# The last pair of experts of a hybrid encoder layer gets its own end: row-half matmuls that add onto sums in PSUM, layer norm from PSUM, last weights in six transfers

## The edit

The last pair leaves the loop and is written out. Its first expert's results are scattered during the gate and up work of the second and added to `y_acc`. The sums then go into PSUM by a matmul with the identity (`start_tile`), tile by tile: tiles 0, 1, 2 and half of tile 3 before the last expert's down product is complete, the other half after. The second expert's scatter adds onto them in PSUM by matmuls over 64 partitions each, since the down product keeps its column halves on the two halves of the partitions (`last_scatter`). Layer norm reads the sums from PSUM: VectorE takes the statistics of tiles 0 and 2, ScalarE those of 1 and 3, GpSimd one pass with the gain. The last two chunks of weights come in two and four transfers in place of one and two.

```diff
-STAT_TILES, SCALED_TILES = 3, 2
 MIX = 3 + 8
+LAST = PAIRS - 1
+TILE_BANKS = (3, 0, 1, 2)
+SUM_TILES = (1, 3)
+LAST_PARTS = {CPP - 2: 2, CPP - 1: 4}
+STORE_ORDER = (0, 2, 1, 3)
...
+        last_scat = [scat, yt[:, 3072:3584].rearrange("p (t n) -> p t n", t=TT)]
+        last_hidT = [hidT, work[:, 0:512].rearrange("p (s n) -> p s n", s=4)]
+        last_y = [ye[:, 512 * e:512 * e + 512] for e in range(2)]
...
-        bank = [ctx.enter_context(nc.psum_tensor(f"bank{n}", [P, 512], F32)) for n in range(8)]
+        two = [ctx.enter_context(nc.psum_tensor(f"bank{n}", [P, 2, 512], F32)) for n in range(4)]
+        bank = [two[n // 2][:, n % 2, :] for n in range(8)]
...
-            with sp.Fori(1, PAIRS) as i:
+            with sp.Fori(1, LAST) as i:
                 for j in range(CPP):
                     sp.wait_ge(exp_used, i * CPP + (j - SLOTS + 1))
                     load_exp(j, i, first=False)
-            for t in (0, 2, 1, 3):
-                if t < SCALED_TILES:
-                    sp.wait_ge(shifted, t + 1)
-                else:
-                    sp.wait_ge(normed, 2 * TT + t - SCALED_TILES + 1)
+            for j in range(CPP):
+                sp.wait_ge(exp_used, LAST * CPP + (j - SLOTS + 1))
+                if j not in LAST_PARTS:
+                    load_exp(j, LAST, first=False)
+                    continue
+                rows = 4 // LAST_PARTS[j]
+                for n, landed in enumerate(last_in[j]):
+                    sp.dma_start(exp_chunk(j, False)[:, rows * n:rows * n + rows],
+                                 exp_src(LAST, j)[:, rows * n:rows * n + rows]).then_inc(landed, 16)
+            for n, t in enumerate(STORE_ORDER):
+                sp.wait_ge(normed, 2 * TT + n + 1)
                 sp.dma_start(out[0, P * t:P * t + P, :], y_acc[:, t, :]).then_inc(stored, 16)
             sp.wait_ge(stored, 16 * TT)
...
+                    pool.wait_ge(summed, 3 * SUM_TILES.index(t) + 3)
+                    nc.gpsimd.tensor_scalar(last_var(t), row_sq(t), 1.0 / D, EPS, ALU.mult, ALU.add).then_inc(var_summed, 1)
+                    pool.wait_ge(var_summed, SUM_TILES.index(t) + 1)
+                else:
+                    pool.wait_ge(var_ready, 2 * TT + t // 2 + 1)
+                nc.gpsimd.tensor_tensor(rstd(t), last_var(t), neg_half, ALU.pow).then_inc(last_rstd[t], 1)
 
             for g in POOL_GROUPS:
...
+            pool.wait_ge(exp_used, EXTRA + 1)
+            for a in range(2):
+                nc.gpsimd.tensor_scalar(y_acc[:, 2 * a:2 * a + 2, :], res[:, 2 * a:2 * a + 2, :], ALPHA, None,
+                                        ALU.mult).then_inc(y_started, 1)
+            last_inverse_std(0)
+            last_inverse_std(2)
+            last_inverse_std(1)
+            pool.wait_ge(scaled, 1)
+            y = y_acc[:, SUM_TILES[0], :]
+            nc.gpsimd.tensor_tensor(y, y, ln[:, 0, :], ALU.mult).then_inc(gained_pool, 1)
+            last_inverse_std(3)
 
         @block.scalar
...
+            def experts(i, last=False):
                 for e in range(2):
                     for g in range(2):
                         act.wait_ge(exp_used, i * CPP + (CPE * e + 4 * g + 3))
                         nc.scalar.activation(silu[g], bank[2 * g][:, :], ACT.Silu).then_inc(silu_done, 1)
                     for g in range(2):
                         act.wait_ge(hid_turned, i * 4 + (2 * e + g + 1))
-                        nc.scalar.activation(hidT, bank[4][:, :].rearrange("p (s n) -> p s n", s=4), ACT.Copy)\
+                        nc.scalar.activation(last_hidT[g] if last and e else hidT, bank[4][:, :].rearrange("p (s n) -> p s n", s=4), ACT.Copy)\
                             .then_inc(hidT_kept, 1)
                     act.wait_ge(exp_used, i * CPP + CPE * (e + 1))
+                    if last:
+                        nc.scalar.activation(last_y[e], bank[5][:, :], ACT.Copy).then_inc(last_ye, 1)
+                        continue
                     for n in range(2):
                         nc.scalar.activation(ye[64 * e:64 * e + 64, 512 * n:512 * n + 512],
                                              bank[5][64 * n:64 * n + 64, :], ACT.Copy).then_inc(ye_kept, 1)
 
-            for t in range(STAT_TILES):
-                act.wait_ge(mix_kept, PAIRS * MIX + 1 - 2 * (TT - 1 - t))
-                if t:
-                    act.wait_ge(summed, 3 * t)
-                nc.scalar.activation(junk, y_acc[:, t, :], ACT.Copy, accum_out=row_sum).then_inc(summed, 1)
-                act.wait_ge(summed, 3 * t + 1)
-                nc.scalar.activation(minus_mean(t), row_sum, ACT.Copy, scale=-1.0 / D).then_inc(summed, 1)
-                act.wait_ge(summed, 3 * t + 2)
-                nc.scalar.activation(junk, y_acc[:, t, :], ACT.Square, bias=minus_mean(t), accum_out=row_sq(t))\
-                    .then_inc(summed, 1)
-            for t in range(SCALED_TILES):
-                act.wait_ge(gained, 2 * TT + t + 1)
-                act.wait_ge(rstd_ready, 2 * TT + t + 1)
-                nc.scalar.activation(y_acc[:, t, :], y_acc[:, t, :], ACT.Copy, scale=rstd(t)).then_inc(scaled, 1)
+            with act.Fori(0, LAST) as i:
+                experts(i)
+            experts(LAST, last=True)
+
+            for n, t in enumerate(SUM_TILES):
+                act.wait_ge(tile_done, t + 1)
+                if n:
+                    act.wait_ge(summed, 3 * n)
+                nc.scalar.activation(junk, tile_psum(t), ACT.Copy, scale=-1.0 / D, accum_out=minus_mean(t)).then_inc(summed, 1)
+                act.wait_ge(summed, 3 * n + 1)
+                nc.scalar.activation(junk, tile_psum(t), ACT.Square, bias=minus_mean(t), accum_out=row_sq(t))\
+                    .then_inc(summed, 2)
+                if n == 0:
+                    nc.scalar.activation(y_acc[:, t, :], tile_psum(t), ACT.Identity, bias=minus_mean(t)).then_inc(centred, 1)
+                    act.wait_ge(centred, 1)
+                    act.wait_ge(last_rstd[t], 1)
+                    nc.scalar.activation(y_acc[:, t, :], y_acc[:, t, :], ACT.Copy, scale=rstd(t)).then_inc(scaled, 1)
...
-            def pair(i, first):
+            def turn_scat(e):
+                pe.wait_ge(picked, PAIRS + e)
+                for t in range(TT):
+                    mm = nc.tensor.transpose(pv[e][:, P * t:P * t + P], pick_g[:, t].rearrange("p e n -> p (e n)"), ident)
+                mm.then_inc(scat_turned, 1)
+
+            def last_scatter(e, t, to, start):
+                for n in range(2):
+                    h = slice(64 * n, 64 * n + 64)
+                    mm = nc.tensor.matmul(to[n], last_scat[e][h, t, :], last_y[e][h, :], start=start, stop=True)
+                return mm
+
+            def start_tile(t, halves=(0, 1)):
+
+                for n in halves:
+                    nc.tensor.matmul(two[TILE_BANKS[t]][:, n, :], ident, y_acc[:, t, 512 * n:512 * n + 512],
+                                     start=True, stop=False)
+
+            def last_down():
+
+
+                done = 4 * LAST + 2
+
+                def turn_hid(g):
+                    pe.wait_ge(hid_ready, done + g + 1)
+                    for s in range(4):
+                        mm = nc.tensor.transpose(bank[4][:, P * s:P * s + P], hid[g][:, P * s:P * s + P], ident)
+                    mm.then_inc(hid_turned, 1)
+
+                def down(g, c):
+                    j = CPE + 8 + 2 * g + c
+                    for s in range(4):
+                        if j in LAST_PARTS:
+                            if s % (4 // LAST_PARTS[j]) == 0:
+                                pe.wait_ge(last_in[j][s * LAST_PARTS[j] // 4], 16)
+                        elif s == 0:
+                            expert_in(LAST, j, False)
+                        for n in range(2):
+                            mm = nc.tensor.matmul(bank[5][64 * n:64 * n + 64, :], last_hidT[g][:, s, 64 * c:64 * c + 64],
+                                                  exp_rhs(j, False, s, n), start=(g, c, s) == (0, 0, 0),
+                                                  stop=(g, c, s) == (1, 1, 3))
+                    mm.then_inc(exp_used, 1)
+
+                turn_hid(0)
+                start_tile(1)
+                pe.wait_ge(hidT_kept, done + 1)
+                down(0, 0)
+                turn_hid(1)
+                start_tile(2)
+                down(0, 1)
+                pe.wait_ge(hidT_kept, done + 2)
+                down(1, 0)
+                down(1, 1)
+                start_tile(3, (0,))
+                pe.wait_ge(last_ye, 2)
+                for t in range(TT):
+                    if t == TT - 1:
+                        start_tile(t, (1,))
+                    last_scatter(1, t, [bank[2 * TILE_BANKS[t] + n] for n in range(2)], start=False).then_inc(tile_done, 1)
+
+            def pair(i, first=False, last=False):
                 pe.wait_ge(half_picked, i + 1)
 
                 pe.wait_ge(mix_kept, i * MIX + 1)
...
```

(111 more changed lines are left out.)

1 line of the change is left out of this document (removed).

## The program it belongs to

```python
affinity = jax.nn.softmax(x @ w_router, axis=-1)               # 512 tokens, 16 experts
gates, idx = lax.top_k(jnp.swapaxes(affinity, 1, 2), 64)       # each expert takes 64 tokens
xe = x[idx]                                                    # 64 x 1024 per expert
hid = silu(xe @ w_gate) * (xe @ w_up)                          # w_gate, w_up: 1024 x 2048
ye = (hid @ w_down) * gates                                    # w_down: 2048 x 1024
moe = scatter_add(idx, ye)                                     # back to 512 x 1024
out = layer_norm(ALPHA * x + moe, ln3_g, ln3_b)
```

## The kernel as it stood

| what | value |
|---|---|
| median of three runs | 1303.69 us (1301.98 to 1304.78) |
| the profiled execution | 1302.29 us, its span 1300.5 us |
| TensorE (PE) busy | 1153.3 us, 89% of the span |
| VectorE (DVE), ScalarE (ACT), GpSimd (POOL) busy | 266.0, 187.7, 122.8 us |
| DMA rate in most slices of the expert part | 426 to 429 GB/s |
| last of the 40 slices | DMA 2 tenths busy, 109 GB/s; VectorE 5, ScalarE 3, GpSimd 3 tenths |

### Profiler output for the unedited kernel

The page is one execution under the profiler, slowest core; times in us unless marked ns, Lnnn a source line. Parts: engine busy times, 40 slices in busy tenths (PEclk is TensorE's granted clock), DMA queues, the critical chain, the costliest instruction groups (busy, mean ns, idle before and its releaser), DMA issues.

```text
span 1300.5 us, 13530 instructions
## 1 busy us (share of the span) xinstructions
PE 1153.3 (89%) x5616; PEld 579.1 (45%) x5616; DVE 266.0 (20%) x462; ACT 187.7 (14%) x345; POOL 122.8 (9%) x60
## 2 busy tenths in 40 slices
PE   6999998999689999989979988997898899789874
PEld 4786776898553343334324322432432243234221
DVE  3012286646620020020002001100200020020005
ACT  2223435033100000010000001000000000010003
POOL 3412233430003000000000000000000000000003
PEclk9999999999689999999999999999999999999998
DMA  7713114065749999999999999999999999999992
GB/s 265 261 65 130 66 65 162 1 236 249 285 150 426 427 429 428 427 427 428 428 426 429 428 429 427 429 428 428 428 428 427 428 428 428 429 427 429 429 426 109
DMA packets 37309, 442.18 MB, mean 340 GB/s; under 512 B 6432, under 2 KB 6560, under 8 KB 10016
## 3 DMA queue, kind: packets, MB, share of 16 engines
q1 hardware_dynamic: 33216, 434.13, 79.7%
q10 hardware_dynamic: 4064, 7.64, 1.7%
HBM read 439.65 MB, written 2.10 MB: 340 GB/s over the span
## 4 chain that ended last, share of the span: by engine, by line
PE 70%; DMA 17%; DVE 6%; ACT 3%; issue 1%; POOL 1%; ACTq 1%; POOLq 0%; SPq 0%; DVEq 0%
PE bank L926 25%; DMA ring<-in_w_exp 16%; PE bank L948 16%; PE bank L885 5%; PE bank L958 4%; PE bank L651 2%; PE bank L631 2%; PE bank L644 2%; PE bank L648 2%; ACT yt L593 1%; PE bank L935 1%; PE bank L623 1%; PE bank L760 1%; PE bank L762 1%; PE bank L761 1%
## 5 line engine op out<-in xcount | busy, mean ns | idle before, releaser
L926 PE MATMUL bank<-ring,yt 128*64 128x512 f32 x2048 | 452.5, 595 | 43.0 <-DMA ring<-in_w_exp 43.0
L926 PEld LDWEIGHTS bank<-ring,yt 128*64 128x64 f32 x2048 | 142.9, 137 | 335.0 <-issue 256.7
L948 PE MATMUL bank<-ring,yt 128*64 128x512 f32 x992 | 221.0, 595 | 29.5 <-ACT yt L593 22.6
L948 PEld LDWEIGHTS bank<-ring,yt 128*64 128x64 f32 x992 | 72.0, 137 | 158.6 <-issue 121.5
L1214 DVE TENSOR_TENSOR work<-bank,work 128x512 f32<-128x512 f32 x32 | 22.1, 692 | 444.5 <-PE bank L926 444.5
L590 ACT ACTIVATE work<-bank 128x512 f32<-128x512 f32 x32 | 19.1, 597 | 550.2 <-PE bank L926 550.2
L384 POOL TENSOR_SCALAR stat<-stat 128x1 f32<-128x1 f32 x3 | 1.7, 554 | 866.7 <-ACT work L608 866.7
L1220 DVE TENSOR_TENSOR xT<-bank,xT 128x512 f32<-128x512 f32 x64 | 44.2, 691 | 165.4 <-PE bank L958 165.4
L885 PE MATMUL bank<-yt,res 128*128 128x128 f32 x512 | 63.2, 283 | 13.3 <-DVE yt L1200 13.3
L885 PEld LDWEIGHTS bank<-yt,res 128*128 128x128 f32 x512 | 60.2, 197 | 25.6 <-DVE xT L1220 17.7
L377 POOL TENSOR_TENSOR piece<-ring,piece 128x1024 fp32r<-128x1024 f32 x24 | 57.8, 2410 | 137.9 <-ACT piece L441 137.9
(11 more groups left out here) (152 smaller groups left out, 939.5 us busy)
## 6 DMA issues: line engine op xcount, KB each, us to landing
ring<-in_w_exp SPq DMA_DIRECT2D x182, 2048.0 KB, 29.8
ring<-in_dense SPq DMA_DIRECT2D x11, 2048.0 KB, 7.9
ring<-in_w_exp SPq DMA_DIRECT2D x16, 1024.0 KB, 32.9
ring<-in_x_turned SPq DMA_DIRECT2D x4, 512.0 KB, 7.0
ring<-in_dense SPq DMA_DIRECT2D x4, 512.0 KB, 9.5
res<-in_na_bias ACTq DMA_DIRECT2D x1, 2048.0 KB, 9.3
res<-in_x SPq DMA_DIRECT2D x1, 2048.0 KB, 7.8
xT<-in_w_exp SPq DMA_DIRECT2D x1, 2048.0 KB, 7.7
```

Of the source, the lines that this page charges most:

```text
L926: mm = nc.tensor.matmul(bank[2 * g + n % 2][64 * c:64 * c + 64, :], xeT[:, kk, 64 * e:64 * e + 64], exp_rhs(j, first, k, c), start=kk == 0 ...
L948: mm = nc.tensor.matmul(bank[5][64 * n:64 * n + 64, :], hidT[:, s, 64 * c:64 * c + 64], exp_rhs(j, first, s, n), start=(g, c, s) == (0, 0, ...
```

## Forecast, written ahead of the run

Expert weights set the pace, then a serial tail carried by VectorE: weight matmuls end at 1276.5, first tile 1278.3, last pass 1292.4 against 1297.45, 5 us less, final store perhaps 0.3 slower: 1298.8 us, range 1295.5 to 1301.3.

## Timing with the edit

The kernel needs nearly the same time, 0.33% less.

The changed kernel takes 1299.03 us (median of six runs, 1297.40 to 1300.52) against 1303.29 us for the kernel before, measured anew beside it. The ratio is 0.9967, with a 95% interval of 0.9954 to 0.9979: 4.3 us faster, and 0.2 us from the forecast 1298.8. One execution of the kernel with only the division of layer norm changed took 5035.64 us and is left out of that kernel's ratio.

The account below looks back on a forecast made before the run.

Parts of the forecast that it names:

- the end of a tail that VectorE carries: After the weights a serial tail: first tile at 1278.3 us, then VectorE's layer norm sets the end, last pass at 1292.4.
- The stream of weights does not get shorter: Last chunks of weights: their bytes stay; six smaller transfers could release matmuls sooner, but TensorE also gets fillers.
- The last weight matmul ends 1.2 us later than before: TensorE at the stream's end: four matmuls with the identity, 3.4 us, partly hidden, move the last weight matmul to 1276.5 us.
- Row halves overlap, 0.9 us a tile: Last scatter on TensorE: row-half matmuls overlap as 64-column ones do, 0.9 us a tile; first tile 1278.3, last 1281.8 us.
- Tiles 0 and 2 take 4.3 us each on VectorE: Layer norm: each needs statistics 1.27, small instructions about 0.4 and two passes of 1.28 us, with gaps; through at 1287.1.
- one pass is slowed by GpSimd's, 1.4 us: Layer norm: GpSimd's one remaining pass of 2.8 us slows a VectorE pass beside it, adding 1.4 us.
- three more passes of 1.3: End of layer norm on VectorE: three passes of 1.3 us end at 1292.4, where the last pass before ended at 1297.45.
- The final store is perhaps 0.3 us slower: End of the kernel: the final store stays, perhaps 0.3 us slower behind the store just ahead of it.
- the sum: VectorE's layer norm: 4.3 us each for two tiles to 1287.1, 1.4 for slowing, three passes of 1.3, ending at 1292.4.
- The way to the other side, 1304 us: Tail gives back all 5 us: row halves apart, TensorE a chunk behind, every VectorE pass slowed; chance of slower 0.03.

## Review

### Why the prediction was right, and where its steps were off

The kernel went from 1303.29 to 1299.03 us because VectorE is free for layer norm 2.2 us after the last weight matmul and no longer 9.2 us after it. The additions of the last scatter, eight of 0.69 us that took turns with TensorE's matmuls, are gone from behind the weights: the first expert's half is added earlier, and the second's is added in PSUM. VectorE's run from there to the end of its last pass is 0.7 us longer than before (13.6 us against 12.9). The tail, from the last weight matmul to the end, went from 25.2 to 19.0 us, and the weights end 1.9 us later, so 4.3 us remain. Four kernels show which part does it; the right column also has the last pair written out and the six transfers, which act before the weights end:

| tail us (median us) | additions by VectorE in SBUF | sums in PSUM |
|---|---|---|
| old division of layer norm | 25.2 (1303.29) | 21.8 (1301.42) |
| new division of layer norm | 27.3 (1305.02) | 19.0 (1299.03) |

The sums in PSUM alone give 3.4 us of tail: ScalarE's first statistics, with which the old division begins, come 1.3 us sooner, and the chain from there to the last pass takes 16.6 us and not 18.6. The new division alone costs 2.1 us: it gives VectorE more passes, 15.0 us of them and not 12.9, and VectorE still begins 9.2 us after the weights. On top of the sums in PSUM the new division gives 2.8 us. Between the two kernels with the new division lie 8.3 us: 7.0 by VectorE's earlier start and 1.4 by a shorter run of passes (13.6 us against 15.0), less 0.1 in the last store. How much of this the earlier addition of the first expert would give without the addition in PSUM was not run.

The prediction had this mechanism, the end of a tail that VectorE carries. That its time came within 0.2 us is in part luck: it forecast a gain of 4.9 us from 1303.69, the gain was 4.3, and the kernel before came out at 1303.29 when it was timed again.

Step by step:

- The stream of weights does not get shorter, and smaller transfers help only as far as the extra matmuls leave room. Right: with the last weights in one transfer and two halves again, the stretch from the last gate and up chunk to the last weight matmul stayed at 22.31 us. Without the four matmuls with the identity that fill tiles 1 and 2 (their sums then lack that part) it was 20.84 us.
- The last weight matmul ends 1.2 us later than before, as four extra matmuls of 0.86 us are only partly hidden. It was 1.9 us. The sign was right, but the account was not: the four took 3.8 us (two rows of 1.88), and yet TensorE's stretch grew by only 0.4 us; 1.5 us came from weights that landed later, which the prediction did not have. At two of the four instruction transfers of 16 KB in the last pair the landings moved from 4.9 us apart to 5.5 and 6.0 us. With the pair written out and nothing else changed the four transfers are there too, and the landings move by 0.7 us; with the loop kept they are absent and the gaps stay 4.9 us. The Trainium skill, "Runtime: NRT & Kernel Launch", section "Instruction fetch mechanics", says that an engine's code is refilled in blocks of 16 KiB over a DMA queue, at a cost "mostly hidden". The traces agree on the size; no cost can be told in the time of the kernel that was only written out, 1302.55 us, but it is there in the landings.
- Row halves overlap, 0.9 us a tile; the first tile 1.8 us after the weights, the last 5.3. Measured: 2.85 us for three tiles, 0.95 each, and 2.2 and 5.9 us after the weights.
- Tiles 0 and 2 take 4.3 us each on VectorE, one pass is slowed by GpSimd's, 1.4 us, then three more passes of 1.3. Right in size: 4.2 us for tile 0; the slowed pass took 2.80 us in place of 1.28; the last three ended 3.7 us later. From the end of the weights to the end of the last pass the sum had 15.9 us, and it took 15.8, with errors of 0.1 to 0.4 us in its terms that cancel. (Two tiles of 4.3 us after 1278.3 give 1286.9; the sum went on from 1287.1.) With GpSimd's pass cut to one column the VectorE pass beside it took 1.28 us and the tail 17.6 us, so the pass does cost 1.4 us of the end.
- The final store is perhaps 0.3 us slower. From the end of the last pass to the end of the span it was 3.2 us against 3.05.
- The way to the other side, 1304 us, needed row halves that do not overlap, TensorE a full chunk behind the stream, and every VectorE pass slowed. The halves overlapped, TensorE ended 2.6 us after the last landing (1276.72 to 1279.33; 2.3 us before), and one pass was slowed.

What the prediction also did not have is that layer norm from PSUM takes most of VectorE's collisions with GpSimd away. Its sum has one slowed pass, the one beside GpSimd's one long pass, and leaves GpSimd's small steps out without a reason; that this came out right is luck. With the same division and the sums in SBUF, GpSimd's power of one column took 1.54 us beside a VectorE pass with two SBUF inputs, and VectorE waited for it; with the sums in PSUM it took 0.55. The Trainium skill, "SBUF — State Buffer", section "Who interferes with whom", states that a VectorE instruction with two SBUF inputs contends with a GpSimd instruction that reads SBUF, and that one with at most one SBUF input does not, outside certain fast modes. The traces agree on both: the VectorE passes with one input in PSUM took 1.27 us and left GpSimd its 0.55, and the pass with both inputs in SBUF ended 1.1 us after GpSimd's 2.35 us pass, as if it had waited until that was nearly over. Before the change the slowed pass began 0.5 us sooner against GpSimd's and took 3.28 us; in both kernels it ended 3.4 us after GpSimd's pass began.

### What to carry to other kernels

Look for the engine that carries the end of a kernel, and ask when it becomes free, before dividing its work anew: the same division of layer norm lost 2.1 us of tail while VectorE was still adding and won 2.8 us once TensorE did the additions in PSUM. Work moved in front of the last load is only free as long as the engine that takes it has slack there: 3.8 us of extra matmuls cost 1.5 us, and with them in place smaller transfers gave nothing. Leaving one operand in PSUM can keep a VectorE pass out of GpSimd's way.

### What was not expected of the hardware

Writing a loop's last pass out brought four 16 KB instruction transfers of 1.1 us into a stretch in which weights streamed at 427 to 428 GB/s. Each set one of the 16 parts of a chunk's landing back by 1.4 to 1.6 us for good. That cost nothing when an early part was hit, as at the first two, and moved the landings of whole chunks when a late one was, by 0.7 us in one kernel and 1.4 us in another. A GpSimd instruction on one column, 0.55 us beside passes with an input in PSUM, took about 1.5 us when it ran beside a VectorE pass of 1024 columns with two SBUF inputs.
